# All eight gates of the first attention computed between the compression units, and its up product among the later attention maps

## The chip, the cores and the metric

One Trainium2 chip, one of its cores. The engines are TensorE (PE; its weight loads are shown as PEld), VectorE (DVE), ScalarE (ACT), GpSimd (POOL) and SyncE (SP, which only issues transfers). The metric is the device time of one execution in microseconds. All arithmetic is float32, done on TensorE as three products of a high and a low half (high x high, high x low, low x high).

## The reference

Two blocks follow each other on 512 tokens of width 1024. The change lies in the first block:

```python
h = rmsnorm(x, norm_mix)
(qa, ka, va, qb, kc, vc, ksl, vsl, kw, vw, g_nsa, g_a, g_b) = split(h @ w_in)
y_a = swa_sink_attention(heads(qa), heads(ka), heads(va), attn_sinks, table_a)   # window of 128
k_cmp, v_cmp = compress(kc, pos_k, w1_k, w2_k), compress(vc, pos_v, w1_v, w2_v)  # gelu(blocks @ w1) @ w2
y_b = nsa_attention(heads(qb), k_cmp, v_cmp, ..., sigmoid(g_nsa), table_b)
merged = sigmoid(g_a) * (y_a @ w_up_a) + sigmoid(g_b) * (y_b @ w_up_b)
x = x + merged @ w_out
```

A feed-forward block with a causal convolution, a norm, and a second block with three more attentions follow. They are the same before and after.

## The kernel before

Activations stand transposed, 128 features by 512 tokens to a tile; `HHI`/`HLO` hold the normed input's two halves, `BHI`/`BLO` 24 tiles for everything between, `X` the residual, `PS` the eight PSUM banks.

All weights come as one stream of units of 128 x 1024 floats (512 KB), in the order of `_PLAN` (L41). Each unit goes through two buffers, c % 2: SP loads `RAW` once POOL is done with the unit two before (L408 to 410); ScalarE copies it to `WHI` (`stream`, L449) once TensorE has finished the unit two before (`unit_used`); POOL subtracts to `WLO` (L435); TensorE waits for that (`arrive`) and does the unit's matmuls (`three`, L1347 to 1349).

The stages in question, in order of time:

- *proj, vtok* (13 and 4 units): projections, and the values of all tokens, in banks 4 to 7.
- *cmp* (8 units, about 121.7 to 156.7): VectorE builds the compression blocks for keys and then for values in `PB` (L924), ScalarE copies them to a high half (L538) and VectorE subtracts the low half (L928). TensorE multiplies each with four units, 12 matmuls of 256 columns to a unit, into banks 2 and 3; ScalarE applies Gelu. In the same stretch ScalarE makes the values' high half and the gates of the second attention (L543, L545), and VectorE prepares angles, of which ScalarE takes Sin (L550, L551).
- *attention ab* (about 156.7 to 322.7): 24 maps. The first eight (y 0 to 7) are the windowed heads y_a, the other sixteen, two to a head, are y_b. All engines run a pipeline over the maps i: TensorE does the scores of map i + 2, the transposes of map i (`turn`, L1480) and the values of map i - 1; VectorE adds bias and finds the maximum (L988), normalises (L1023) and makes low halves (L898); ScalarE does exponentials (L608) and high halves (L591, L623). Finished heads lie in tiles 0 to 7 (`y_lo` counts them). Heads alternate between banks 6 and 7.
- *merge* (24 units, about 322.7 to 460): for each of eight output tiles a unit for gate a, one for gate b, and one that holds the tile's columns of w_up_a and w_up_b (four sub-blocks each). VectorE scales the gate banks by `RSTD` (L860), ScalarE takes the sigmoid (L646), VectorE multiplies with the up products (L1099), adds (L1102), and the sum's two halves become the input of *wout*. Tiles 2 to 7 run in a hardware loop of three turns.

`RSTD` stands in `PB`, the residual input in `X` is not touched before *wout* adds to it.

Of the kernel before, what the change touches and what calls it, by code (L numbers as in the profile page):

```python
# [22 lines left out]
P = 128  # L23
# [17 lines left out]
_PLAN = [("proj", 13), ("vtok", 4), ("cmp", 8), ("merge", 24), ("wout", 8), ("ffn", 2 * NF),  # L41
# [3 lines left out]
for _n, _c in _PLAN:  # L45
    UNIT[_n] = NU
    NU += _c

# [34 lines left out]
def build(nc, t, out):  # L83
    from contextlib import ExitStack
    ctx = ExitStack()
    with ctx:
# [82 lines left out]
        SCALED = dict(proj=0, merge=11, ffn=27, z=27 + 2 * NF)  # L169
# [229 lines left out]
        def _(sp):  # L399
# [7 lines left out]
            with sp.Fori(1, NU // 2) as i:  # L407
# [31 lines left out]
        def _(act):  # L439
# [94 lines left out]
            act.wait_ge(n_rstd, 1)  # L534
            for c in range(4):
                if c in (1, 2):
                    act.wait_ge(cb_built, c)
                    act.activation(cat(0, 10 + 4 * c, 4), PB[:, 0:2048], ACT.Copy).then_inc(cb_hi, 1)  # L538
                if c == 3:
                    used(u + 3)  # L540
                    vh = cat(0, V_AT, 3).rearrange("p (t n) -> p t n", t=NT)
                    for tk in range(NT):
                        act.activation(vh[:, tk, :], PS[:, 4 + tk, 0:384], ACT.Copy, scale=RT[:, tk:tk + 1]).then_inc(v_hi, 1)  # L543
                    for tk in range(NT):
                        ins = act.activation(GATE[:, tk, :], PS[:, 4 + tk, 384:408], ACT.Sigmoid, scale=RT[:, tk:tk + 1])  # L545
                    ins.then_inc(v_hi, 1)
                stream(u + c + 2)

            act.wait_ge(ang_ready, 1)
            act.activation(COS[:, :, 16:32], COS[:, :, 16:32], ACT.Sin)  # L550
            act.activation(SIN[:, :, 16:32], SIN[:, :, 16:32], ACT.Sin).then_inc(sin_ready, 1)  # L551
            u = UNIT["cmp"]
            for c in range(8):
# [5 lines left out]
                act.dma_start(BCMP[:, c, :], bias_c[c]).then_inc(ld_cmp, 16)  # L559
                if c % 4 == 3:  # L560
                    used(u + c)
                    w = c // 4
                    act.activation(FX[:, 6, 256 * w:256 * w + 256], PS[:, 2 + w, 0:256], ACT.Gelu_apprx_tanh).then_inc(gelu_done, 1)


            def attention(name):
                maps, pts = GROUP[name]
                A = ATT[name]
                for i in range(-1, len(maps) + 2):
                    if name == "ab" and i == 1:  # L570
                        act.wait_ge(gelu_t, 1)
                        act.activation(FX[:, 7, :], PS[:, 5, :], ACT.Copy).then_inc(gelu_copied, 1)
# [20 lines left out]
                    if i + 1 < len(maps):  # L593
# [45 lines left out]
            def merge(i):  # L639
                for s in range(2):  # L640
                    for e in range(2):
                        c = u + 3 * s + e
                        act.wait_ge(scaled, 4 * i + (SCALED["merge"] + 2 * s + e + 1))
                        if not isinstance(i, int):
                            act.wait_ge(merge_dve, 8 * i + (4 * s - 8 + 2 + 1))
                        act.activation(FX[:, 2 * e + s, :], PS[:, 4 * s + e, :], ACT.Sigmoid).then_inc(merge_act, 1)  # L646
                        stream(c + 2, 6, i)
                    c = u + 3 * s + 2
                    stream(c + 2, 6, i)
                    act.wait_ge(merge_dve, 8 * i + (4 * s + 3))  # L650
                    dst = hi(14 + s) if isinstance(i, int) else \
                        BHI[:, bass.ds(2 * i + (14 + s), 1), :].rearrange("p a b -> p (a b)")
                    act.activation(dst, FX[:, 4 + s, :], ACT.Copy).then_inc(merge_act, 1)
            merge(0)
            with act.Fori(1, 4) as i:
                merge(i)
# [179 lines left out]
        def _(dve):  # L836
# [78 lines left out]
            for w in range(2):  # L915
                if w:
                    dve.wait_ge(cb_lo, 1)
# [8 lines left out]
                ins.then_inc(cb_built, 1)  # L926
                dve.wait_ge(cb_hi, w + 1)
                dve.tensor_tensor(cat(1, 14 + 4 * w, 4), PB[:, 0:2048], cat(0, 14 + 4 * w, 4).bitcast(F),  # L928
                                  ALU.subtract).then_inc(cb_lo, 1)
            dve.wait_ge(cb_built, 2)  # L930
            link(dve.memset(FX[:, 0, :], 0.0))

# [7 lines left out]
            for dst, shift in ((COS, 0.25), (SIN, 0.0)):  # L940
# [8 lines left out]
            dve.memset(SS[:, :], 1.0).then_inc(ang_ready, 1)  # L949
            vh, vl = [cat(w, V_AT, 3).rearrange("p (t n) -> p t n", t=NT) for w in (0, 1)]  # L950
            for tk in range(NT):
                dve.wait_ge(v_hi, NT + 1)
                dve.scalar_tensor_tensor(out=vl[:, tk, :], in0=PS[:, 4 + tk, 0:384], scalar=RT[:, tk:tk + 1],
# [827 lines left out]
```

## Time and profile before

| | us |
|---|---|
| median of 3 runs | 1277.34 (1276.98 to 1282.07) |
| the profiled execution | 1285.66 |
| its span, first to last instruction | 1283.9 |
| compression stage, 121.7 to 156.7 | 35.0 |
| attention ab, 156.7 to 322.7 | 166.0 |
| merge, 322.7 to 460.0 | 137.3 |

The stages' bounds are TensorE's: the first matmul of one kind after the last of another. Times below count from the span's start. A matmul's end is modelled, so that busy times of TensorE overlap somewhat; start times of consecutive matmuls give the real rate. TensorE's clock has two levels, 1.2 and 2.4 GHz; the granted clock is a share of the higher.

### The profile page before, as it was taken

What the parts mean: (1) busy time and instruction counts of PE and PEld (TensorE: products, weight loads), DVE (VectorE), ACT (ScalarE), POOL (GpSimd) and SP (SyncE); (2) the same over time, 40 slices, a digit from 0 to 9 for tenths busy, and PEclk for the clock granted to TensorE, in tenths of its full rate; (3) what the DMA queues carried; (4) which work ended last, traced back from release to release, by engine and by line L of the source; (5) the groups of instructions that cost most, each with busy time, mean ns of one, the idle gap of its engine ahead of it and who ended that gap; (6) DMA issues with size and microseconds to landing.
All of it is one profiled execution on the core that took longest, in us unless ns stands there. A gap on an engine that the chain in (4) does not pass through costs nothing.

```text
span 1283.9 us, 16253 instructions
## 1 busy us (share of the span) xinstructions
PE 1150.7 (90%) x5378; PEld 963.0 (75%) x5378; DVE 681.5 (53%) x1486; ACT 555.4 (43%) x1138; POOL 386.7 (30%) x170
## 2 busy tenths in 40 slices
PE   6997689999999999999999999998987886655889
PEld 4776678888888877888888888886876775555777
DVE  4427477878233356455555432241767377677851
ACT  5224486666322234444444433243334355534631
POOL 2244600000344443444444444344443300010012
PEclk9989777999999999999999999898998966866999
DMA  5452410000122222222222232232221200000003
GB/s 181 99 169 68 153 50 20 26 17 9 66 98 92 91 96 81 99 98 98 98 98 98 98 132 99 86 110 99 87 94 50 99 1 0 1 33 16 2 17 115
DMA packets 32273, 97.68 MB, mean 76 GB/s; under 512 B 5547, under 2 KB 7723, under 8 KB 32043
## 3 DMA queue, kind: packets, MB, share of 16 engines
q1 hardware_dynamic: 23420, 84.45, 19.1%
q10 hardware_dynamic: 8800, 12.54, 3.2%
q8 instruction: 31, 0.51, 0.2%
q14 instruction: 22, 0.18, 0.0%
HBM read 94.74 MB, written 5.61 MB: 78 GB/s over the span
## 4 chain that ended last, share of the span: by engine, by line
issue 61%; POOL 14%; PE 13%; DVE 7%; ACT 2%; DMA 1%; POOLq 1%; ACTq 0%; DVEq 0%
POOL WLO L435 14%; PE PS L1347 4%; PE PS L1348 3%; PE PS L1349 3%; DVE BLO L898 1%; PE PS L1480 1%; DVE PB L988 1%; DVE PB L1023 1%; PE PS L1609 1%; DMA X<-xT 1%; DVE PB L1085 1%; ACT PB L608 1%; DVE HLO L1260 0%; DVE BLO L1260 0%; POOLq L431 0%
## 5 line engine op out<-in xcount | busy, mean ns | idle before, releaser
L435 POOL TENSOR_TENSOR WLO<-RAW,WHI 128x1024 fp32r<-128x1024 f32 x158 | 384.4, 2433 | 885.8 <-ACT WHI L449 885.6
L449 ACT ACTIVATE WHI<-RAW 128x1024 fp32r<-128x1024 f32 x160 | 169.1, 1057 | 358.2 <-PE PS L1349 331.8
L1347 PE MATMUL PS<-HHI,WHI 128*128 128x512 f32 x648 | 257.7, 398 | 17.0 <-DVE HLO L876 9.2
L1348 PE MATMUL PS<-HLO,WHI 128*128 128x512 f32 x648 | 255.1, 394 | 0.0
L1349 PE MATMUL PS<-HHI,WLO 128*128 128x512 f32 x648 | 255.1, 394 | 0.0
L1347 PEld LDWEIGHTS PS<-HHI,WHI 128*128 128x128 f32 x648 | 123.6, 191 | 46.0 <-issue 15.2
L1347 PE MATMUL PS<-BHI,WHI 128*128 128x512 f32 x368 | 144.7, 393 | 1.3 <-DVE BLO L898 1.0
L1349 PE MATMUL PS<-BHI,WLO 128*128 128x512 f32 x368 | 144.2, 392 | 0.0
L1348 PE MATMUL PS<-BLO,WHI 128*128 128x512 f32 x368 | 144.1, 392 | 0.0
L1348 PEld LDWEIGHTS PS<-HLO,WHI 128*128 128x128 f32 x648 | 123.8, 191 | 26.5 <-issue 0.8
L1349 PEld LDWEIGHTS PS<-HHI,WLO 128*128 128x128 f32 x648 | 123.4, 190 | 26.1
L1347 PE MATMUL PS<-BHI 128*128 128x256 f32 (+10 forms) x316 | 113.7, 361 | 23.6 <-ACT PB L608 9.7
L860 DVE TENSOR_TENSOR PS<-PS,PB 128x512 f32<-128x512 f32 x71 | 49.5, 697 | 139.5 <-PE PS L1349 138.3
L898 DVE TENSOR_TENSOR BLO<-PS,BHI 128x256 fp32r<-128x256 f32 (+4 forms) x196 | 89.8, 511 | 37.6 <-ACT BHI L513 14.5
L1348 PE MATMUL PS<-BLO,BHI 128*128 128x256 f32 (+10 forms) x316 | 106.5, 337 | 0.0
L1349 PE MATMUL PS<-BHI,BLO 128*128 128x256 f32 (+10 forms) x316 | 106.2, 336 | 0.0
L608 ACT ACTIVATE PB<-PB,ST 128x256 f32<-128x256 f32 (+2 forms) x192 | 95.3, 499 | 17.3 <-DVE ST L988 15.4
L1347 PEld LDWEIGHTS PS<-BHI 128*128 128x128 f32 (+2 forms) x316 | 68.1, 216 | 33.5 <-DVE ST L988 11.0
L1480 PE MATMUL PS<-IDN,PB 128*128 128x128 f32 x368 | 67.4, 326 | 21.6 <-DVE BLO L898 14.5
L1347 PEld LDWEIGHTS PS<-BHI,WHI 128*128 128x128 f32 x368 | 69.8, 190 | 17.0 <-DVE BLO L898 1.5
L1349 PEld LDWEIGHTS PS<-BHI,WLO 128*128 128x128 f32 x368 | 69.6, 189 | 14.7
L1348 PEld LDWEIGHTS PS<-BLO,WHI 128*128 128x128 f32 x368 | 69.8, 190 | 14.2
(230 smaller groups left out, 1662.0 us busy)
## 6 DMA issues: line engine op xcount, KB each, us to landing
RAW<-wstream SPq DMA_DIRECT2D x160, 512.0 KB, 3.2
X<-xT ACTq DMA_DIRECT2D x4, 512.0 KB, 9.7
bias_b<-bias_rows ACTq DMA_DIRECT2D x2, 1024.0 KB
FX<-bias_b ACTq DMA_DIRECT2D x8, 256.0 KB, 2.6
outT<-X ACTq DMA_DIRECT2D x8, 256.0 KB, 2.5
bias_a<-bias_rows ACTq DMA_DIRECT2D x1, 1024.0 KB
FX<-bias_a ACTq DMA_DIRECT2D x8, 128.0 KB, 2.0
FX<-memT ACTq DMA_DIRECT2D x1, 1024.0 KB, 4.9
```

Source lines behind the costliest of these rows:

```text
L435: pool.tensor_tensor(WLO[:, s, :], RAW[:, s, :], WHI[:, s, :].bitcast(F), ALU.subtract).then_inc(split_lo, 1)
L449: act.activation(WHI[:, c % 2, :], RAW[:, c % 2, :], ACT.Copy).then_inc(split_hi, 1)
L608: ins = act.activation(dst, src, ACT.Exp, bias=stat(m, NMAX)[:, q:q + 1], scale=sc, accum_out=stat(m, SUM)[:, q:q + 1])
L860: dve.tensor_tensor(PS[:, bank, :], PS[:, bank, :], RSTD, ALU.mult).then_inc(scaled, 1)
L898: return dve.tensor_tensor(dst_lo, src, dst_hi.bitcast(F), ALU.subtract)
L988: ins = dve.tensor_tensor_reduce(prob_of(m, q), PS[:, b, o:o + nk], bias_of(m, q), -m["scale"], init, ALU.add, ALU.min, stat(m, NMAX)[:, q ...
L1023: ins = dve.tensor_scalar(ap, ap, w, None, ALU.mult)
L1085: dve.reciprocal(YSQ, YSQ).then_inc(dm_rin, 1)
L1347: pe.matmul(dst, a[0], b[0], start=first, stop=False, **kw)
L1348: pe.matmul(dst, a[0], b[1], start=False, stop=False, **kw)
L1349: return pe.matmul(dst, a[1], b[0], start=False, stop=last, **kw)
L1480: ins = pe.transpose(PS[:, 3 + b, o + j * P:o + (j + 1) * P], pr[:, p0:p0 + P], IDN[:, :])
```

## The change

The eight gate-a units leave the merge. They alternate with the eight compression units (stage `gc`): gate n, compression n. Each gate has a bank of its own from `GA_BANK`, the compression keeps bank 2 for both of its halves. VectorE writes the scaled gate into `X[:, n]`, ScalarE takes the sigmoid there. Hence `X`'s tiles have to be loaded again from the input, in the merge on ScalarE's queue, before *wout*.

The product y_a @ w_up_a is regrouped to four units (`ua`, two output tiles to a unit) and computed in eight halves of 12 matmuls, at attention steps i = 10, 12, ... 22 and 23, between scores and transposes, into the bank of the pair 6 and 7 that is free at that time (the last into bank 2); VectorE multiplies it with the gate in `X`. The gates b of the first two tiles are computed at the end of the attention. The merge keeps two gates b and one unit of w_up_b for each pair of tiles, written out instead of looped. SP's loads are written out too, since the order of units no longer is that of the array.

On ScalarE the order around *vtok* changes: the last value unit's weights are converted ahead of the compression blocks, and the values' high half ahead of the second set of blocks; Sin and one Gelu (for both halves) stand at the end of `gc`. On VectorE the values' low half stands ahead of the second set's low half, the angles are interleaved with the scaling of gates 0 to 2, and the copies of the sine tables move into the merge. The core of the diff:

```diff
-_PLAN = [("proj", 13), ("vtok", 4), ("cmp", 8), ("merge", 24), ("wout", 8), ("ffn", 2 * NF),
+GC = [(kind, n) for n in range(8) for kind in ("ga", "cmp")]
+GA_BANK = [0, 1, 5, 3, 4, 5, 3, 4]
+UA_FILL = {**{10 + 2 * n: n for n in range(7)}, 23: 7}
+_PLAN = [("proj", 13), ("vtok", 4), ("gc", 16), ("ua", 4), ("merge", 12), ("wout", 8), ("ffn", 2 * NF),
...
@@ -532,35 +564,44 @@
             for c in range(4):
-                if c in (1, 2):
-                    act.wait_ge(cb_built, c)
-                    act.activation(cat(0, 10 + 4 * c, 4), PB[:, 0:2048], ACT.Copy).then_inc(cb_hi, 1)
-                if c == 3:
-                    used(u + 3)
...
+                if c == 2:
+                    blocks_high(0)
                 stream(u + c + 2)
...
+            ins.then_inc(v_hi, 1)
+            blocks_high(1)
+
+            def gate_a(n):
+                act.wait_ge(ga_done, n + 1)
+                act.activation(X[:, n, :], X[:, n, :], ACT.Sigmoid).then_inc(ga_sig, 1)
+
+            u = UNIT["gc"]
+            for c in range(16):
                 stream(u + c + 2)
...
+                if c and GC[c - 1][0] == "ga":
+                    gate_a(GC[c - 1][1])
+            act.wait_ge(ang_ready, 1)
+            act.activation(COS[:, :, 16:32], COS[:, :, 16:32], ACT.Sin)
+            act.activation(SIN[:, :, 16:32], SIN[:, :, 16:32], ACT.Sin).then_inc(sin_ready, 1)
+            act.activation(FX[:, 6, :], PS[:, 2, :], ACT.Gelu_apprx_tanh).then_inc(gelu_done, 1)
...
+                    if name == "ab" and UA_FILL.get(i - 1, 0) % 2:
+                        stream(UNIT["ua"] + UA_FILL[i - 1] // 2 + 2)
...
@@ -636,24 +679,17 @@
+                for e in range(2):
+                    act.wait_ge(merge_dve, 6 * j + 3 + e)
+                    act.activation(hi(14 + 2 * j + e), FX[:, 4 + 2 * e + s, :], ACT.Copy).then_inc(merge_act, 1)
+                    act.dma_start(X[:, 2 * j + e, :], t["xT"][:, 2 * j + e, :]).then_inc(ld_xr, 16)
...
@@ -924,9 +960,34 @@
+            def gate_a(n, c):
+                dve.wait_ge(unit_used, c + 1)
+                dve.tensor_tensor(X[:, n, :], PS[:, GA_BANK[n], :], RSTD, ALU.mult).then_inc(ga_done, 1)
...
+            blocks(0)
+            blocks_low(0)
+            dve.wait_ge(cb_lo, 1)
+            blocks(1)
...
+                dve.wait_ge(v_hi, NT + 1)
...
+            blocks_low(1)
             dve.wait_ge(cb_built, 2)
             link(dve.memset(FX[:, 0, :], 0.0))
+            gate_a_in_gc(0)
...
+                    if name == "ab" and i - 1 in UA_FILL:
+                        n = UA_FILL[i - 1]
...
+                        dve.tensor_tensor(X[:, n, :], PS[:, ua_bank(n), :], X[:, n, :], ALU.mult).then_inc(ua_done, 1)
...
@@ -1087,28 +1150,29 @@
+                for e in range(2):
+                    dve.wait_ge(merge_dve, 6 * j + 1 + e)
+                    dve.tensor_tensor(FX[:, 4 + 2 * e + s, :], FX[:, 4 + 2 * e + s, :], X[:, 2 * j + e, :],
+                                      ALU.add).then_inc(merge_dve, 1)
...
+            dve.wait_ge(ld_xr, 16 * KT)
             residual("wout", 1, x1_done, 1)
...
@@ -1417,26 +1482,36 @@
+            for c, (kind, n) in enumerate(GC):
+                if kind == "ga":
+                    if n == 2:
+                        pe.wait_ge(v_lo, 4)
+                        pe.wait_ge(v_hi, 5)
+                    if n >= 5:
+                        pe.wait_ge(ga_done, n - 2)
+                    gate_a(n, u + c)
+                    continue
...
                     if 0 <= i + 2 < len(maps):
                         scores(A, maps[i + 2])
+                    if name == "ab":
+                        filler(A, i)
                     if 0 <= i < len(maps) and maps[i].get("mode") != "hold":
                         turn(A, maps[i])
...
+                    if n == 7:
+                        pe.wait_ge(A["biased"], ab[-1]["g1"])
+                    else:
+                        pe.wait_ge(A["y_lo"], 8 + n)
+                    half = 4 * (n % 2)
+                    unit_T(c, ua_bank(n), lambda j: (hi(j - half), lo(j - half)),
+                           subs=range(half, half + 4)).then_inc(unit_used if n % 2 else ua_half, 1)
+                if i == len(ab):
+                    gate_b(0, 0)
...
-                  {0: (merge_dve, 26), 6: (merge_dve, 28), 7: (merge_dve, 32)})
+                  {0: (merge_dve, 18), 6: (merge_dve, 23), 7: (merge_dve, 24)})
```

## Rows read from the trace of the kernel before

**Rows 1.** Stretch, length, busy PE, PEld, DVE, ACT, POOL (instructions), clock, DMA, GB/s.
```profile
121.70:156.70 35.00, 19.32 (x97) 17.65 (x96) 16.00 (x25) 17.58 (x24) 20.61 (x9) 0.71 0.39 131
156.70:207.00 50.30, 46.18 (x260) 41.75 (x260) 36.56 (x161) 37.66 (x146) 4.19 (x2) 0.70 0.14 45
207.00:222.00 15.00, 14.30 (x90) 12.56 (x89) 12.28 (x55) 11.10 (x40) 0.00 (x0) 0.87 0.07 20
222.00:322.70 100.70, 96.10 (x630) 84.32 (x630) 80.24 (x328) 65.58 (x229) 0.00 (x0) 0.97 0.06 17
322.70:460.00 137.30, 136.25 (x602) 112.28 (x601) 48.64 (x50) 40.17 (x50) 57.48 (x24) 1.00 0.27 92
```
**Rows 2.** Timeline of TensorE in the merge: start, duration, instruction; two matmuls, three apart.
```profile
331.11 0.39 PE L1348 MATMUL PS<-HLO,WHI 128*128 128x512 f32 x1
...
331.79 0.39 PE L1348 MATMUL PS<-HLO,WHI 128*128 128x512 f32 x1
```

**Rows 3.** Timeline of TensorE: starts after gaps, in brackets idle before and its releaser.
```profile
65.47 0.77 PE L1347 MATMUL PS<-HHI,WHI 128*128 128x512 f32 x1 [3.51 <-POOL WLO L435]
...
117.01 0.45 PE L1347 MATMUL PS<-WHI,HHI 128*128 128x408 f32 x1 [2.55 <-POOL WLO L435]
...
143.93 0.36 PE L1347 MATMUL PS<-WHI,BHI 128*128 128x256 f32 x1 [1.30 <-POOL WLO L435]
...
145.31 0.28 PE L1349 MATMUL PS<-WHI,BLO 128*128 128x256 f32 x1
...
151.78 0.39 PE L1347 MATMUL PS<-WHI,BHI 128*128 128x256 f32 x1 [3.44 <-POOL WLO L435]
...
153.23 0.42 PE L1348 MATMUL PS<-WLO,BHI 128*128 128x256 f32 x1
...
512.92 0.50 PE L1347 MATMUL PS<-HHI,WHI 128*128 128x512 f32 x1 [2.73 <-POOL WLO L435]
```

**Rows 4.** Timeline of ScalarE from proj to the compression stage.
```profile
73.86 1.06 ACT L449 ACTIVATE WHI<-RAW 128x1024 fp32r<-128x1024 f32 x1 [8.50 <-PE PS L1349]
...
110.52 1.92 ACT L538 ACTIVATE BHI<-PB 128x2048 fp32r<-128x2048 f32 x1 [3.90 <-DVE PB L924]
...
123.64 1.98 ACT L543 ACTIVATE BHI<-PS,RT 128x384 fp32r<-128x384 f32 x4
...
127.60 1.07 ACT L449 ACTIVATE WHI<-RAW 128x1024 fp32r<-128x1024 f32 x1
```

**Rows 5.** POOL's and VectorE's timeline, POOL's line 435 (min/median/max ns), the stream's transfers.
```profile
113.46 3.50 POOL L435 TENSOR_TENSOR WLO<-RAW,WHI 128x1024 fp32r<-128x1024 f32 x1 [3.78 <-ACT WHI L449]
...
112.47 2.29 DVE L928 TENSOR_TENSOR BLO<-PB,BHI 128x2048 fp32r<-128x2048 f32 x1 [1.98 <-ACT BHI L538]
114.80 6.04 DVE L924 TENSOR_TENSOR PB<-FX,CL 64x496 f32<-64x496 f32 x4
...
L435 POOL TENSOR_TENSOR WLO<-RAW,WHI x158: 2341/2397/4688, 19.7 to 1271.0; 128x1024 fp32r<-128x1024 f32 x158
...
RAW<-wstream SPq DMA_DIRECT2D x160, 512.0 KB, 3.2
```

**Rows 6.** Timeline of ScalarE at the start of the attention.
```profile
158.98 1.28 ACT L599 ACT_TABLE_LOAD   x1
160.28 0.29 ACT L599 ACTIVATE ST<-RW,ST 128x1 f32<-128x1 f32 x1
```

**Rows 7.** Timeline of TensorE in the attention: transposes of an odd map, and before the last.
```profile
264.17 1.22 PE L1480 MATMUL PS<-IDN,PB 128*128 128x128 f32 x8 [0.25 <-DVE BLO L898]
...
313.06 0.41 PE L1480 MATMUL PS<-IDN,PB 128*128 128x128 f32 x2 [1.54 <-DVE BLO L898]
```

**Rows 8.** End of the merge: VectorE's products, line 1102 (min/median/max ns), TensorE's next start.
```profile
453.80 1.29 DVE L1099 TENSOR_TENSOR FX<-PS,FX 128x512 f32<-128x512 f32 x2 [4.95 <-PE PS L1349]
...
L1102 DVE TENSOR_TENSOR FX<-FX x8: 2305/2666/2826, 340.6 to 455.1; 128x512 f32<-128x512 f32 x8
...
459.36 0.50 PE L1347 MATMUL PS<-BHI,WHI 128*128 128x512 f32 x1 [1.05 <-DVE BLO L898]
```

More of the change, by code:

```diff
@@ L167, in build @@
             ("sq", "acc", "tot", "rin", "rstd", "hi", "lo", "scaled")]
-        SCALED = dict(proj=0, merge=11, ffn=27, z=27 + 2 * NF)
+        SCALED = dict(proj=0, merge=11, ffn=19, z=19 + 2 * NF)
+        ga_done, ga_sig, ua_half, ua_done, ld_xr = [sem(s) for s in ("ga_done", "ga_sig", "ua_half", "ua_done", "ld_xr")]
         spread, mem_sq = sem("spread"), sem("mem_sq")
@@ L405, in _ @@
             sp.dma_start(POS[:, :], t["pos"]).then_inc(ld_small, 16)
-            with sp.Fori(1, NU // 2) as i:
+            w = t["wstream"]
+            for c in range(2, UNIT["wout"] + 1):
+                sp.wait_ge(split_lo, c - 1)
+                dst = RAW[:, c % 2, :]
+                halves = dst.rearrange("p (u c) -> p u c", u=2)
+                if c < UNIT["gc"]:
+                    src = w[c]
+                elif c < UNIT["ua"]:
+                    kind, n = GC[c - UNIT["gc"]]
+                    src = w[17 + n] if kind == "cmp" else w[25 + 3 * n]
+                elif c < UNIT["merge"]:
+                    n = 27 + 6 * (c - UNIT["ua"])
+                    dst, src = halves, w[n:n + 4:3, :, 0:512].rearrange("u p c -> p u c")
+                elif c < UNIT["wout"]:
+                    j, e = divmod(c - UNIT["merge"], 3)
+                    n = 27 + 6 * j
+                    if e < 2:
+                        src = w[26 + 3 * (2 * j + e)]
+                    else:
+                        dst, src = halves, w[n:n + 4:3, :, 512:1024].rearrange("u p c -> p u c")
+                else:
+                    src = w[c]
+                sp.dma_start(dst, src).then_inc(raw_loaded[c % 2], 16)
+            with sp.Fori((UNIT["wout"] + 1) // 2, NU // 2) as i:
                 for s in range(2):
@@ L638, in _ @@
             u = UNIT["merge"]
[L639 to L656, printed above, removed]
+            for j in range(4):
+                s = j % 2
+                for e in range(2):
+                    act.wait_ge(scaled, SCALED["merge"] + 2 * j + e + 1)
+                    act.activation(FX[:, 2 * e + s, :], PS[:, 4 * s + e, :], ACT.Sigmoid).then_inc(merge_act, 1)
+                    stream(u + 3 * j + e + 2)
+                stream(u + 3 * j + 4)
+                for e in range(2):
+                    act.wait_ge(merge_dve, 6 * j + 3 + e)
+                    act.activation(hi(14 + 2 * j + e), FX[:, 4 + 2 * e + s, :], ACT.Copy).then_inc(merge_act, 1)
+                    act.dma_start(X[:, 2 * j + e, :], t["xT"][:, 2 * j + e, :]).then_inc(ld_xr, 16)
             def memory_high():
@@ L914, in _, with blocks @@
             link(dve.memset(PB[:, 0:2048], 0.0))
-            for w in range(2):
-                if w:
-                    dve.wait_ge(cb_lo, 1)
+            def blocks(w):
                 for g in range(2):
@@ L948, in _ @@
                 link(dve.tensor_scalar(r, r, -3.1415925, None, ALU.max))
[L949 to L953, printed above, removed]
-                                         in1=vh[:, tk, :].bitcast(F), op0=ALU.mult, op1=ALU.subtract).then_inc(v_lo, 1)
-            dve.wait_ge(sin_ready, 1)
-            link(dve.tensor_copy(COS[:, :, 0:16], COS[:, :, 16:32]))
-            link(dve.tensor_scalar(SIN[:, :, 0:16], SIN[:, :, 16:32], -1.0, None, ALU.mult))
+                if n == 2:
+                    dve.memset(SS[:, :], 1.0).then_inc(ang_ready, 1)
+                gate_a_in_gc(n)
+            for n in range(3, 8):
+                gate_a_in_gc(n)
             def biased(A, m):
@@ L1494, in values @@
                         pe.wait_ge(A["y_hi"], y - 1)
+                if m["first"] and name == "ab" and y > 8:
+                    pe.wait_ge(ua_done, y - 8)
                 pt = pts[m["n"] % 2]
```

154 lines of the change are left out of this document (85 added, 69 removed).

## Prediction

> **What bounds the kernel now.** I began with the table of stretches, since the change moves work between three stages that have different limits. In the merge TensorE is the bound: busy 136.25 of 137.30 us at granted clock 1.00 [rows 1], and its 512-column matmuls start 0.68/3 = 0.227 us apart [rows 2], so a unit of 24 takes 5.44 us. Taking 12 of 24 units out of there is worth 65.3 us. In the compression stage (121.7 to 156.7) TensorE is not the bound: busy 19.32 of 35.00 us at 0.71 [rows 1], and each gap ends on POOL's low half of the next weights [rows 3]. One such unit needs 1.5 us at full clock (143.93 to 145.31, and one spacing [rows 3]), eight need 12, so some 23 us lie open. In the attention two losses show: from 207.0 on 5.3 us of idle and a mean clock near 0.96 [rows 1]. TensorE has nearly the same work after the change; the gain can only come from these open stretches, and a gate put into them costs 5.44 us wherever it stands.
>
> **The change part by part.** Times are on the clock of the profiled execution.
>
> 1. *Last token-value unit.* Today ScalarE stands on the first compression blocks until 110.52 plus 1.92, then converts that unit's weights; POOL runs from 113.46 to 116.96 and TensorE starts at 117.01 after 2.55 us idle [rows 3 to 5]. The new order puts the conversion ahead of the blocks, so the weights are there when the unit before ends. TensorE is 2.8 us earlier, at 118.9 instead of 121.7.
>
> 2. *Gate 0 and its successor.* Gate 0 follows at once to 124.35, the first compression unit to 125.8. Gate 1's weights are late. ScalarE converts the first compression unit's weights from 119.0 to 120.1, does the token values, a table load and the gates (3.96 us today from 123.64 to 127.60 [rows 4]), ending at 124.1, and then the second set of blocks (1.92) to 126.1, as VectorE builds that set until 124.2: its four additions, 6.04 us with one conversion in between today [rows 5], now meet two. Gate 1's conversion runs to 127.2. POOL then meets VectorE's 2.29 us subtraction of the second blocks (126.3 to 128.6): the like pair today made POOL's operation 3.50 instead of 2.40 [rows 5]. Gate 1 starts near 131.0, a gap of 5.2 us. After a gap of 3.51 us the first matmul took 0.77 and the clock was half; after 2.55 and 2.73 the first took 0.45 and 0.50 and it was full [rows 3]. So gate 1 starts at 1.2 GHz: 8.2 us, as the unit from 65.47 to about 73.7, whose end released ScalarE at 73.86, against 5.44 [rows 2 to 4]. It ends at 139.25.
>
> 3. *Gates 2 to 7.* Gate and compression units alternate over two weight buffers, so a gate's weights can be converted only once the gate before has ended: 1.06 on ScalarE, 2.40 on POOL and 0.3 for handovers (113.46 to 117.01 leaves 0.05 behind POOL; an estimate for all three) [rows 4, 5] make 3.8 us. The compression unit fills 1.5 of it. Each pair takes 5.44 + 3.8 + 0.1 of restart = 9.3 us, with 2.3 idle. I keep the clock at full there, since 2.55 and 2.73 kept it and the short units from 143.93 still ran at full after 1.30 idle [rows 3]. Transfers of 3.2 us [rows 5] land within the 9.3. Gate 7 starts at 143.1 + 5 x 9.3 = 189.6 and the last compression unit ends at 196.6. Attention starts **39.9 us later** (bounds 35, gate 1 at full clock and POOL unhindered, and 58, below as a rival). The scaling into X (0.7 each, read from PSUM) and the sigmoid lie beside TensorE's gate; the bank reuse from gate 5 on waits two gates back.
>
> 4. *Start of the attention.* The two Sin and the Gelu now stand behind the last conversion on ScalarE, each with a table load of 1.28, then Exp's load. 1.06 + 0.6 + 1.28 + 0.5 + 1.28 + 0.6 + 1.28 = 6.6 us from the last compression unit to the first exponential; today from 156.7, where the last compression unit ends, to 160.28: 3.5 [rows 6]. Queued behind: the transposes of Gelu on TensorE, and the first maps' exponentials. **+3.1** (0 to 5: the next matmuls ran at half clock today, so part may come back).
>
> 5. *Eight halves of the first up product in the attention.* 8 x 12 x 0.227 = 21.8 us more on TensorE. What can hide them is idle and low clock from their first place on, at about 222: 4.6 us idle, of which 1.54 in one place before the last turns, and in a pair of maps the waits on VectorE's low half before the odd map's transposes, of which 0.25 is the row [rows 1, 7]. The clock of 0.97 over 100.7 us is 6 us at half, 3 lost [rows 1]; and short waits that the modelled matmul ends conceal, some 0.3 a pair, 2 in all (an estimate from the 0.25 row). I take 9.0 hidden: **+12.8**. VectorE is busy 80.24 of 100.70 [rows 1]; its eight products of 0.7 fit. Bounds: 6 (part of the half-clock stretch before 222 is gained as well) and 31 (nothing hidden, and each of four new conversions on POOL, none in today's row for this stretch [rows 1], holds VectorE 2.4).
>    On that last point: additions of two SBUF operands beside POOL's conversions take 2.67 us [rows 8] where a product with a PSUM operand runs 1.29 for two. The Trainium skill (SBUF — State Buffer, "Who interferes with whom") says that VectorE and GpSimd take a shared port pair in turn, with full blocking, also for some single-input VectorE modes such as tensor_scalar; the 2.67 agrees. By that rule the attention's scalings would be blocked by the four conversions; at 2.4 each the sum would be 9.6 us worse, were VectorE the bound there.
>
> 6. *Merge.* Twelve units are left: **-65.3**. X is loaded again by eight transfers of 256 KB on ScalarE's queue; they follow each tile's high copy and end before the first output tile is added, one unit later. The sine copies lie in VectorE's free time.
>
> 7. *End of the merge.* The last two tiles finish together: two products (1.29), two additions, the first behind POOL (up to 2.67 [rows 8]), two low halves. TensorE has six of eight sub-products to do (4.1) instead of seven, so the idle before 459.36, 1.05 [rows 8], becomes about 1.7: **+0.7** (0 to 3).
>
> **Sum:** 39.9 + 3.1 + 12.8 - 65.3 + 0.7 = -8.8. Against the profiled execution's own 1285.66 that is 1276.9. That execution ran 8.3 above the median of 1277.34; carried over, the forecast is **1268.5 us**.
>
> **Rivals.**
> - *The clock falls in every gap between gates (slower).* Gates 2 to 7 would each take 8.2 instead of 5.44: 6 x 2.76 = 16.6, giving 1285. For it: after 3.44 us idle the clock fell within one short unit, and the two gaps that kept it were single ones [rows 3]. Against: the gaps here are 2.3. It decides if a stretched handover on POOL or VectorE brings the gaps from the 2.55 and 2.73 that kept the clock to the 3.44 and 3.51 that cost it. Chance 0.12.
> - *Nothing is hidden in the attention (no change).* If the maps are bound by the chain TensorE, ScalarE, VectorE and the filler simply lengthens that chain, 9.0 us come back: 1277.5. For: a filler stands ahead of the even map's transposes, where the rows show no long wait. Against: delaying these gives VectorE the lead that the odd map lacks. Chance 0.2.
> - *More is hidden (faster).* TensorE's clock is 0.70 from 156.7 to 207.0 [rows 1]; entering the attention warm might save 5 there, gate 1 starting at full clock 2.8: 1260. Chance 0.17.
> - *The interleave does not work as drawn.* ScalarE serves in order; if VectorE's sine chain holds gate 1's or 2's scaling, ScalarE stands on it with the next conversion queued behind, one or two gaps grow by some 3 us, to 1274. Chance 0.08.
>
> **How the numbers follow.** The forecast has 0.43, with its own range 1262 to 1274. About 0.5% (6.4 us) is what a measurement of this kernel can tell from no change: faster is below 1270.9, slower above 1283.7. Three quarters of the forecast and the whole of the third rival are faster, 0.49; the slow rival and the top of the second give 0.14 slower; the rest, 0.37, is the same. The range 1257 to 1282 takes in all but the slow rival and the lower part of the fast one, so some 0.2 is left out.
>
> **What would show it.** Right: gates begin 9.3 us apart with idle of about 2.3 ended by POOL and clock 1.00; the first scores near 196; the attention 182 us long in place of 166; merge stretch of 12 units without idle but for some 1.7 at its end. Wrong: first matmuls of 0.77 at the gates, odd maps' turns still waiting on VectorE beside fillers, VectorE operations of over 2 us in the attention, or an idle TensorE before gate 1 well over 5 us.

## The result, and the profile after

The changed kernel takes 1288.40 us (median of 11 runs, 1283.54 to 1292.08), the kernel before beside it 1279.11 (11 runs, 1276.98 to 1282.07). The ratio is 1.0073, with a 95% interval of 1.0059 to 1.0088: slower by 9.3 us, where 1268.5 and faster was forecast, and outside the range of 1257 to 1282.

| | before | after |
|---|---|---|
| median, us | 1279.11 | 1288.40 |
| profiled execution, its span, us | 1285.66, 1283.9 | 1291.76, 1290.0 |
| mean granted clock of TensorE | 0.917 | 0.921 |

The two profiled executions stand 6.1 apart, less than the medians, since before's lies 6.6 above its median and after's 3.4 above. The traces are read at points that both kernels have:

| point in the program | before, us | after, us | later by | forecast |
|---|---|---|---|---|
| first scores of the attention | 156.74 | 200.62 | 43.9 | 39.9 |
| first values on the compressed keys (ninth map) | 225.72 | 269.26 | 43.5 | 43.0 |
| first output projection | 459.36 | 463.39 | 4.0 | -8.8 |
| first feed-forward unit | 512.92 | 517.73 | 4.8 | -8.8 |
| end of the span | 1283.9 | 1290.0 | 6.1 | -8.8 |

So of the 14.9 us between forecast and trace, 4.0 arise up to the first scores, 3.5 are given back in the first eight maps, 12.3 arise between the ninth map and the output projection, and the last 2.1 behind it, where the code is the same. The stretches of after answer to [rows 1]. The columns are start and end, length, busy time of PE, PEld, DVE, ACT and POOL with their instructions, TensorE's granted clock, DMA share and GB/s; the first three stretches end at the first two points of the table and where the merge's gates begin (388.67), the fourth at the first output projection, and two slices of 10 us follow:

```profile
121.00:200.62 79.62, 61.05 (x276) 50.44 (x274) 22.85 (x32) 23.28 (x28) 35.78 (x16) 0.89 0.32 106
200.62:269.26 68.64, 59.15 (x370) 52.68 (x370) 52.39 (x226) 55.85 (x201) 4.60 (x2) 0.83 0.12 36
269.26:388.67 119.41, 112.36 (x693) 97.03 (x693) 81.69 (x326) 65.41 (x222) 7.99 (x4) 0.97 0.09 27
388.67:463.39 74.72, 72.66 (x321) 58.84 (x319) 29.66 (x34) 23.51 (x30) 31.92 (x13) 1.00 0.33 110
160.00:170.00 10.00, 7.97 (x31) 6.55 (x32) 0.60 (x1) 2.04 (x3) 4.35 (x2) 0.83 0.34 109
170.00:180.00 10.00, 7.70 (x43) 6.57 (x41) 0.78 (x2) 3.15 (x4) 4.74 (x2) 1.00 0.30 105
```

**The gates.** TensorE's starts after gaps, in the timeline of after (start, duration, instruction, in brackets the idle time before and what ended it); these are gates 1 to 5, and answer to [rows 3]:

```profile
129.74 0.80 PE L1412 MATMUL PS<-HHI,WHI 128*128 128x512 f32 x1 [4.95 <-POOL WLO L467]
...
141.72 0.61 PE L1412 MATMUL PS<-HHI,WHI 128*128 128x512 f32 x1 [2.32 <-POOL WLO L467]
...
152.65 0.50 PE L1412 MATMUL PS<-HHI,WHI 128*128 128x512 f32 x1 [2.21 <-POOL WLO L467]
...
162.03 0.52 PE L1412 MATMUL PS<-HHI,WHI 128*128 128x512 f32 x1 [2.21 <-POOL WLO L467]
...
173.09 0.47 PE L1412 MATMUL PS<-HHI,WHI 128*128 128x512 f32 x1 [2.30 <-POOL WLO L467]
```

The gaps are the forecast 2.3, and 4.95 ahead of gate 1 where 5.2 was forecast. The starts are not 9.3 apart but 10.9, 9.4, 11.1, and then 9.4 and 11.0. From gate 2 on a gate takes 7.15 us and the next 5.55, in turn, and the two slices shown have a clock of 0.83 (gate 4) and 1.00 (gate 5).

**The attention with a filler.** Two maps, one even and one odd, make a period. First before, where the even map's transposes start at 257.79 and the next even map's at 271.59, 13.80 later; VectorE's first bias addition of the pair, and TensorE's start of the odd map's transposes:

```profile
259.25 0.43 DVE L988 CUSTOM_DVE_ANT_0 PB<-PS,FX 128x256 f32<-128x256 f32 x1 [2.19 <-PE PS L1480]
```

```profile
263.51 0.41 PE L1480 MATMUL PS<-IDN,PB 128*128 128x128 f32 x2 [0.32 <-DVE BLO L898]
```

The same places of after, with a filler (290.96 to 293.82) ahead of the even map's transposes; the next even map's begin at 311.01, 17.19 later. TensorE:

```profile
293.82 0.38 PE L1559 MATMUL PS<-IDN,PB 128*128 128x128 f32 x2
...
300.07 0.41 PE L1559 MATMUL PS<-IDN,PB 128*128 128x128 f32 x2 [0.93 <-DVE BLO L934]
```

VectorE, from its wait to the low halves that release the odd map (line 1108 is the new product of gate and up product):

```profile
295.21 0.42 DVE L1043 CUSTOM_DVE_ANT_0 PB<-PS,FX 128x256 f32<-128x256 f32 x1 [4.98 <-PE PS L1559]
...
297.72 1.27 DVE L1078 TENSOR_SCALAR PB<-PB,ST 128x256 f32<-128x256 f32 x4
298.91 0.68 DVE L1108 TENSOR_TENSOR X<-PS,X 128x512 f32<-128x512 f32 x1
299.51 2.42 DVE L934 TENSOR_TENSOR BLO<-PS,BHI 128x256 fp32r<-128x256 f32 x5
```

VectorE stands still for the whole filler, 4.98 against 2.19: its bias addition writes the probability buffer that the even map's transposes still have to read, and waits for these in the program (L1022). It is not given a lead, it loses 2.8 us; and then the product's 0.6 (298.91 to 299.51) stands ahead of the low halves, so the odd map's transposes wait 0.93 in place of 0.32. The period grew by 3.4 us for a filler of 2.9.

**Ends and starts.** The other gaps of TensorE that the forecast spoke of, in the timeline of after: the first transposes of the attention, the merge's first product with w_up_b, the first output projection and the first feed-forward unit.

```profile
211.06 1.75 PE L1559 MATMUL PS<-IDN,PB 128*128 128x128 f32 x7 [1.58 <-DVE PB L1078]
...
402.51 0.47 PE L1412 MATMUL PS<-BHI,WHI 128*128 128x512 f32 x1 [0.76 <-POOL WLO L467]
...
463.39 0.50 PE L1412 MATMUL PS<-BHI,WHI 128*128 128x512 f32 x1 [1.31 <-DVE BLO L934]
...
517.73 0.79 PE L1412 MATMUL PS<-HHI,WHI 128*128 128x512 f32 x1 [2.73 <-POOL WLO L467]
```

### The profile page after: what moved, and what is told of

It reads as the page before. It is cut to its first block, busy times and chain, and to the rows that moved or that the text cites. A ratio compares the mean times of both kernels' runs of the same rounds, so it can differ in the third digit from the quotient of the medians.

```text
span 1290.0 us, 15990 instructions
## 1 busy us (share of the span) xinstructions
PE 1148.2 (89%) x5378; PEld 957.1 (74%) x5378; DVE 675.5 (52%) x1486; ACT 554.5 (43%) x1137; POOL 388.0 (30%) x170
## 4 chain that ended last, share of the span: by engine, by line
issue 62%; POOL 14%; PE 13%; DVE 7%; ACT 2%; DMA 1%; POOLq 1%; ACTq 0%; DVEq 0%
POOL WLO L467 14%; PE PS L1412 4%; PE PS L1414 3%; PE PS L1413 3%; DVE BLO L934 1%; PE PS L1559 1%; DVE PB L1043 1%; DVE PB L1078 1%; PE PS L1710 1%; DMA X<-xT 1%; DVE PB L1148 1%; ACT PB L649 1%; DVE HLO L1325 0%; DVE BLO L1325 0%; POOLq L463 0%
## 5 line engine op out<-in xcount | busy, mean ns | idle before, releaser
L1412 PE MATMUL PS<-HHI,WHI 128*128 128x512 f32 x648 | 261.5, 404 | 35.7 <-POOL WLO L467 25.0
L1413 PE MATMUL PS<-HLO,WHI 128*128 128x512 f32 x648 | 258.4, 399 | 0.0
L1414 PE MATMUL PS<-HHI,WLO 128*128 128x512 f32 x648 | 258.0, 398 | 0.0
L896 DVE TENSOR_TENSOR PS<-PS,PB 128x512 f32<-128x512 f32 x63 | 43.9, 697 | 114.5 <-PE PS L1414 113.2
L1559 PEld LDWEIGHTS PS<-IDN,PB 128*128 128x128 f32 x368 | 48.7, 163 | 45.0 <-issue 35.6
L632 ACT ACTIVATE BHI<-PS 128x256 fp32r<-128x256 f32 (+3 forms) x144 | 51.3, 420 | 70.4 <-PE PS L1554 48.4
```

The lines of the kernel that those rows point to most:

```text
L632: ins = act.activation(*turned_aps(m, pt, q, 0), ACT.Copy)
L896: dve.tensor_tensor(PS[:, bank, :], PS[:, bank, :], RSTD, ALU.mult).then_inc(scaled, 1)
L1412: pe.matmul(dst, a[0], b[0], start=first, stop=False, **kw)
L1413: pe.matmul(dst, a[0], b[1], start=False, stop=False, **kw)
L1414: return pe.matmul(dst, a[1], b[0], start=False, stop=last, **kw)
L1559: ins = pe.transpose(PS[:, 3 + b, o + j * P:o + (j + 1) * P], pr[:, p0:p0 + P], IDN[:, :])
```

## The experiments

**Theory 1:** a filler in the attention hides nothing, since it only shifts the chain TensorE, VectorE, TensorE, and the product's place costs some more. **Theory 2:** the gates lose the clock in every second gap. **Theory 3:** ScalarE's order makes the gap ahead of gate 1. **Rivals:** TensorE is the bound in the attention wherever the filler stands, or the loss lies elsewhere (the conversions on POOL in the attention, the start of the attention). Undoing the suspected causes one at a time came first.

**Filler behind the transposes.** The eight halves stand behind the even map's transposes, so that VectorE's next map can start.

```
-                    if name == "ab":
-                        filler(A, i)
                     if 0 <= i < len(maps) and maps[i].get("mode") != "hold":
                         turn(A, maps[i])
+                    if name == "ab":
+                        filler(A, i)
```

> One part moved: the half up product stands behind the transposes of the even map instead of ahead of them. Theory 1 (the loop through the even map's transposes): VectorE writes map i + 2's biased scores into the buffer that map i's transposes read, so everything ahead of these transposes lengthens the loop; behind them the half product lies in the wait for the odd map. A pair of maps falls from 17.2 us to about 15.4, seven pairs give 12 us: about 1276 us. Rival (TensorE is the bound, 2.9 us each wherever they stand): no change, 1288.

Measured: 1285.00 (1282.11 to 1289.69), 1.0045 of before [1.0029, 1.0060]. The wait is gone; the even map's transposes of two neighbouring periods, with VectorE's start between them:

```profile
326.61 0.44 PE L1559 MATMUL PS<-IDN,PB 128*128 128x128 f32 x2
...
342.15 0.44 PE L1559 MATMUL PS<-IDN,PB 128*128 128x128 f32 x2
```

```profile
328.06 0.42 DVE L1043 CUSTOM_DVE_ANT_0 PB<-PS,FX 128x256 f32<-128x256 f32 x1 [2.20 <-PE PS L1559]
```

VectorE waits 2.20 as before the change, and this period is 15.54 in place of 17.19: 1.7 us, of which eight would be 13. But the stage gave only 4 (269.26 to 388.67 was 119.4, here 115.5). TensorE now shows no idle there (as far as modelled ends let one see), and its clock fell to 0.81 to 0.85 in three slices of 10 us that follow each other, as

```profile
290.00:300.00 10.00, 10.00 (x50) 8.48 (x49) 6.16 (x28) 6.87 (x23) 0.83 (x1) 0.83 0.00 0
300.00:310.00 10.00, 10.00 (x63) 8.66 (x62) 5.75 (x22) 4.31 (x14) 1.55 (x1) 0.85 0.25 82
```

So the wait was as Theory 1 has it, but the expected time of 1276 was missed by 9.

**Product behind the low halves.** VectorE multiplies gate and up product after the low halves that TensorE waits for.

```
-                    if name == "ab" and i - 1 in UA_FILL:
-                        ... dve.tensor_tensor(X[:, n, :], PS[:, ua_bank(n), :], X[:, n, :], ALU.mult)
                     ... low halves of map i - 1
+                    if name == "ab" and i - 1 in UA_FILL:
+                        ... dve.tensor_tensor(X[:, n, :], PS[:, ua_bank(n), :], X[:, n, :], ALU.mult)
```

> One part moved: VectorE's product of up product and gate (0.68 us) stands behind the low halves of the even map instead of ahead of them; the filler stays where it is. Theory 1: these low halves release the odd map's transposes, whose wait falls by 0.6 us a pair, 4 us in all: 1284. Rival (TensorE bound): no change, 1288.

Measured: 1284.50 (1282.58 to 1291.99), 1.0039 [1.0023, 1.0056], as expected. The odd map's transposes wait 0.32 to 0.34 again, and the period is 16.80 in place of 17.19:

```profile
285.05 0.41 PE L1559 MATMUL PS<-IDN,PB 128*128 128x128 f32 x2 [0.32 <-DVE BLO L934]
...
301.85 0.41 PE L1559 MATMUL PS<-IDN,PB 128*128 128x128 f32 x2 [0.34 <-DVE BLO L934]
```

**Matmuls between the gates.** Eight matmuls of 512 columns, into a bank that nobody reads, behind the compression units 1 to 6.

```
+                if n == 1:
+                    pe.wait_ge(v_lo, 4)
+                    pe.wait_ge(v_hi, 5)
+                if 1 <= n < 7:
+                    for j in range(8):
+                        pe.matmul(PS[:, 6, :], HHI[:, j, 0:P], HHI[:, j, :], start=True, stop=True)
```

> Added: eight matmuls of 512 columns of no use behind each of the compression units 1 to 6, into a bank that is free there, so that TensorE works in the gaps of 2.3 us. Theory 2 (the gaps cost the clock in every second gate, 7.15 instead of 5.5 us): gates 2 to 7 all take about 5.5 us, three times 1.7 less: 1283. Rival (the half clock comes from elsewhere, from transfers or from the weights): gates 2, 4 and 6 stay at 7.15 and the time stays at 1288 or rises by what the matmuls delay.

Measured: 1284.74 (1277.24 to 1288.98), 1.0025 [0.9999, 1.0050]. The gaps are filled and the gates stand 9.4 to 9.5 apart, every one of them 5.5 to 5.6 long:

```profile
136.10 0.47 PE L1412 MATMUL PS<-HHI,WHI 128*128 128x512 f32 x1 [0.51 <-POOL WLO L467]
...
145.51 0.50 PE L1412 MATMUL PS<-HHI,WHI 128*128 128x512 f32 x1 [0.42 <-POOL WLO L467]
```

From gate 1's start to the first scores it takes 66.3 us (124.22 to 190.51) where after took 70.9 (129.74 to 200.62). That the gaps bring the half clock in every second gate, and that filling them gives 4.6 us back, is shown by the trace. The median is 3.7 below after, and 1.7 above the 1283 expected.

**Second blocks later.** ScalarE converts gate 1's weights before the second set of compression blocks.

```
             ins.then_inc(v_hi, 1)
-            blocks_high(1)
...
             for c in range(16):
                 stream(u + c + 2)
                 if c == 0:
+                    blocks_high(1)
```

> One part moved: ScalarE makes the second set of blocks behind gate 1's weight conversion instead of ahead of it. Theory 3 (ScalarE's order makes the gap of 4.95 us before gate 1): the gap falls to about 2.5 to 3 us, gate 1 starts at full clock or nearly: 2 to 5 us less, 1284 to 1286. Rival (POOL's meeting with VectorE makes it, or the clock stays at half): 1287 to 1288.

Measured: 1286.68 (1279.87 to 1291.35), 1.0057 [1.0036, 1.0078]. The gap ahead of gate 1 is 2.22 in place of 4.95:

```profile
121.03 0.80 PE L1412 MATMUL PS<-HHI,WHI 128*128 128x512 f32 x1 [2.22 <-POOL WLO L467]
...
132.04 0.47 PE L1412 MATMUL PS<-HHI,WHI 128*128 128x512 f32 x1 [2.32 <-POOL WLO L467]
```

The time is 0.7 us above the range that was expected: the gap is won and no more, since gate 1 begins at half clock all the same, behind a gap of 2.22, and gate 2 behind one of 2.32 does not. Gates 1, 3, 5 and 7 lose clock here, where in after it was 1, 2, 4 and 6. In the next kernel, whose code is the same up to this point, gate 1 ran at full clock behind the same gap:

```profile
120.59 0.50 PE L1412 MATMUL PS<-HHI,WHI 128*128 128x512 f32 x1 [2.22 <-POOL WLO L467]
```

So the length of the gap alone doesn't decide it.

**The four together.** No new edit: the four diffs above in one kernel.

> The four edits tried one by one, together: the filler behind the even map's turn, the product behind the low halves, eight 512-column matmuls of no use behind each of the units 1 to 6 of the compression, and the second half of the weight blocks after the first gate's conversion. If each acts where it was seen to act (attention stage 119.4 to about 115.4 us, the gates 4.6 us shorter, the gap ahead of the first gate 2.7 us shorter), the time is 1288.4 - 4.0 - 4.6 - 2.7 = 1277, within 3 us of the kernel before: even with the waits and the clock mended the change gains nothing, because the filler's 21.8 us of matmuls lie on the path. Rival: the cost sits elsewhere and the gains don't add up, 1283 to 1286.

Measured: 1276.68 (1273.03 to 1280.72), 0.9966 [0.9937, 0.9995], as the three theories add up (1277), and a little below before.

**Up product behind the attention.** The gates stay where the change put them; the eight halves of the up product follow the last map, in banks 2 to 5, and their weights' conversions and VectorE's products follow with them.

```
-UA_FILL = {**{10 + 2 * n: n for n in range(7)}, 23: 7}
+UA_FILL = {}
...
             attention("ab")
+            for n in range(8):
+                ... unit_T(UNIT["ua"] + n // 2, ua_bank(n), ..., subs=range(half, half + 4))
+            gate_b(0, 0)
+            gate_b(0, 1)
```

> The gates stay between the compression units, and all eight halves of the up product go behind the attention, so the attention has no filler. If the fillers hid nothing and cost 24.4 us for 21.8 us of matmuls, the time falls by about 2.6 us, to 1285 to 1287. Rival, as in the sum of the prediction: the attention's waits hid 9 us of them, and the time rises by about 9 us, to 1297.

Measured: 1284.11 (1282.15 to 1289.70), 1.0019 [0.9992, 1.0047]. The rival, with 9 us hidden, is out by 13. The stretches from the ninth map's compressed values to the end of the maps, and to the first output projection, in this kernel:

```profile
266.11:362.98 96.87, 92.65 (x609) 81.39 (x609) 76.62 (x318) 62.13 (x218) 0.00 (x0) 0.96 0.06 17
266.11:456.44 190.33, 184.80 (x1011) 156.48 (x1010) 111.73 (x360) 89.88 (x252) 39.95 (x16) 0.98 0.19 60
```

and before:

```profile
225.72:322.66 96.94, 92.71 (x609) 81.41 (x609) 76.63 (x318) 62.12 (x218) 0.00 (x0) 0.96 0.06 17
225.72:459.36 233.64, 228.36 (x1207) 193.18 (x1206) 124.80 (x368) 102.29 (x268) 57.48 (x24) 0.99 0.18 61
```

The maps alone take what they took. And before's 233.64 less 65.3 for the twelve units that left the merge plus 21.8 of up product would be 190.1 if nothing were hidden: here it is 190.33, with the filler behind the transposes 190.20, with the product late 190.18, with all four edits 190.18. In after it is 194.13. On balance the eight halves hide nothing in any of these places, and as the change put them they cost 3.8 to 4 more than their work. Behind the transposes a period at full clock does hide some, 2.7 us of matmuls (12 at 0.227) for 15.54 - 13.80 = 1.7, about 6 in six periods. But three of these six ran partly at half clock (17.17, 18.76 and 17.21 us), 6.5 over in all, where the maps alone lose 1.8 that way (14.41 and 15.03 in place of 13.80). The last two halves hide nothing (5.4 for 5.4), and 0.76 goes to a wait in the merge that this kernel lacks. With that the gain is gone.

**Matmuls in the first maps.** To the four edits, six matmuls of 512 columns into an unread bank behind the transposes of each of the first eight maps, where the clock was 0.72 to 0.83 in the profiles up to here.

```
                         turn(A, maps[i])
+                    if name == "ab" and 0 <= i < 8:
+                        for j in range(6):
+                            pe.matmul(PS[:, 5, :], HHI[:, j, 0:P], HHI[:, j, :], start=True, stop=True)
```

> The four edits together, and six 512-column matmuls of no use behind the turn of each of the attention's first eight maps. The first maps ran at a mean granted clock of 0.75 to 0.83 and lose 12 to 17 us by it. If that clock is what they lose and the added matmuls (1.36 us at full clock for each map, 10.9 us in all) lie in waits or bring the clock up, the time falls by 3 to 8 us against the four edits alone, to some 1270 to 1274. Rival: the added matmuls lie on TensorE's path, and the time rises by up to 11 us, to 1288.

Measured: 1281.70 (1276.12 to 1292.42), 1.0007 [0.9976, 1.0038]: 5 us above the four edits, though the two ratios' intervals overlap. The median is as the rival has it. In this kernel's profile the first maps took 75.71 us where the four edits took 69.75, although their clock rose from 0.78 to 0.84:

```profile
194.48:270.19 75.71, 70.32 (x419) 61.63 (x418) 52.39 (x226) 55.75 (x201) 4.61 (x2) 0.84 0.11 32
```

The added matmuls cost more than the clock gave. How much more is not sharp, since the same eight maps take 68.64 to 74.16 us in kernels that don't touch them.

**And the two sines earlier.** The same, with the sines at the tenth step (c == 9) of the gates' stretch on ScalarE.

```
+                if c == 9:
+                    act.wait_ge(ang_ready, 1)
+                    ... two activations with Sin
-            act.wait_ge(ang_ready, 1)
-            ... two activations with Sin
             act.activation(FX[:, 6, :], PS[:, 2, :], ACT.Gelu_apprx_tanh)
```

> As the four edits with the added matmuls in the first eight maps, and the two sines moved up ScalarE's queue, behind the ninth unit of the compression, so that one table load lies beside the gates and not between the last unit and the first exponential. If that load and the sines stand on the path to the first exponential, it falls by 1.5 to 2 us against the kernel without the move. Rival: Gelu's load and the transposes set that start anyway, and nothing changes.

Measured: 1281.12 (1276.00 to 1288.93), 1.0006 [0.9978, 1.0034]. From the first scores to the first transposes it is 8.7 us in place of 10.4 (186.48 to 195.20, against 184.58 to 195.02 in the four edits), so the sines and their table load did stand there; the median doesn't show it.

These runs left one question: what keeps the gates 9.4 apart even at full clock. A gate's weights lie in the slot of the gate before; their conversion takes 1.06 on ScalarE and then 2.4 on POOL and can start only when that gate ends.

**Gates' weights in halves.** The changed kernel, with the conversion of the eight gate units alone made in two halves of 512 columns; TensorE starts a gate on the first.

```
+                    act.activation(WHI[:, s, 0:512], RAW[:, s, 0:512], ACT.Copy).then_inc(half_hi, 1)
+                    act.activation(WHI[:, s, 512:1024], RAW[:, s, 512:1024], ACT.Copy).then_inc(split_hi, 1)
...
+                    pool.wait_ge(half_hi, n + 1)
+                    pool.tensor_tensor(WLO[:, s, 0:512], ..., ALU.subtract).then_inc(half_lo, 1)
+                    pool.wait_ge(split_hi, c + 1)
+                    pool.tensor_tensor(WLO[:, s, 512:1024], ..., ALU.subtract).then_inc(split_lo, 1)
...
-                unit_T(c, GA_BANK[n], H).then_inc(unit_used, 1)
+                pe.wait_ge(half_lo, n + 1)
+                for j in range(8):
+                    if j == 4:
+                        arrive(c)
+                    ins = three(PS[:, GA_BANK[n], :], weight(c, j), H(j), j == 0, j == 7)
+                ins.then_inc(unit_used, 1)
```

> The changed kernel, with each gate's weight unit alone converted and handed over in two halves of 512 columns, so that a gate's first four products need only the first half. Between the compression units a gate now waits 2.2 to 2.3 us behind each unit for the whole conversion (1.06 us on ScalarE, 2.4 us on GpSimd, one behind the other), and the gates stand 9.4 or 11.0 us apart. If that handover of the weight slot is what keeps them apart, the wait falls to about 0.4 us, the clock holds, the gates stand about 7.3 us apart, and the time falls by some 6 x (10.2 - 7.3) = 17 us, to about 1271, below the kernel before. Rival: another thing sets the pace (the transfer of the weights, GpSimd's own 4.8 us for two units, ScalarE's queue), the gates stay 9 us apart, and only the clock is won: 1282 to 1285.

Measured: 1274.19 (1269.86 to 1279.71), 0.9947 [0.9921, 0.9973]: 14 us below after, and below before. TensorE's starts of gates 2 to 4:

```profile
137.87 0.47 PE L1433 MATMUL PS<-HHI,WHI 128*128 128x512 f32 x1 [0.80 <-POOL WLO L477]
...
145.73 0.50 PE L1433 MATMUL PS<-HHI,WHI 128*128 128x512 f32 x1 [0.71 <-POOL WLO L477]
...
153.65 0.50 PE L1433 MATMUL PS<-HHI,WHI 128*128 128x512 f32 x1 [0.71 <-POOL WLO L477]
```

and POOL's conversions, two halves for a gate and the whole of a compression unit:

```profile
144.40 1.28 POOL L477 TENSOR_TENSOR WLO<-RAW,WHI 128x512 fp32r<-128x512 f32 x1 [3.07 <-ACT WHI L499]
145.63 1.30 POOL L479 TENSOR_TENSOR WLO<-RAW,WHI 128x512 fp32r<-128x512 f32 x1
146.88 2.41 POOL L466 TENSOR_TENSOR WLO<-RAW,WHI 128x1024 fp32r<-128x1024 f32 x1
```

The wait is 0.7 to 0.8 where 0.4 was expected, the starts 7.9 apart, the clock 1.00. The handover of the slot was the pace of the gates; POOL, with 3 us of idle a period, was not. From gate 1's start to the first scores it takes 57.4 us (127.21 to 184.60) where after took 70.9. Of these 13.5 some 5 are the clock, which filling the gaps gave back as well, and the rest is the shorter wait.

**Halves with the other edits.** The halves, the filler behind the transposes, the product late, the second blocks late; no added matmuls.

> The gates' units in two halves, with the filler behind the even map's turn, the product behind the low halves and the second weight blocks after the first gate's conversion, and no matmuls without use. If the three sums add (17 us for the halves, 4 for the attention, 2.7 for the first gate), 1288 - 24 = 1264. Rival: the pace of the gates is set elsewhere, and it stays near the 1277 of the four edits.

Measured: 1264.55 (6 runs, 1263.84 to 1278.79), 0.9900 [0.9861, 0.9940], as the sum of the parts. The attention starts at 173.70, the gates' stretch runs at full clock, and the rest is the 190 us of above:

```profile
121.00:173.70 52.70, 48.31 (x245) 40.27 (x244) 15.46 (x27) 18.20 (x26) 33.09 (x20) 1.00 0.44 143
```

**And the sines earlier.** The same with the move of the sines shown above.

> The same with the two sines moved up ScalarE's queue, behind the ninth unit of the stretch: 1.7 us less to the first transposes if the table load then lies beside the gates, 1262; rival: the load now delays a conversion that the shorter gaps no longer hide, and nothing is won.

Measured: 1265.61 (6 runs, 1263.05 to 1268.80), 0.9890 [0.9866, 0.9914]. The first transposes come 1.7 us sooner after the first scores (8.7 against 10.4), as before, but the median is no lower than without the move, so no gain can be claimed for it. Its profile also shows that the 190 us are not a constant: from the ninth map to the first output projection it took 194.81, with the later maps at clock 0.90, and the first eight maps 64.70 where the kernel without the move took 71.01. The two are the fastest versions found, 1.0 to 1.1% under the kernel before.

## Why the prediction was wrong, by its steps

- **Bound of the merge, item 6: right.** With 65.3 taken for the twelve units the later stretch comes out within 0.3 us (190.1 worked out, 190.33 with the up product behind the maps), and what is left of the merge runs at clock 1.00. One wait in it was not forecast, 0.76 ahead of its first product with w_up_b.
- **Items 1 and 2: right within 1.3 us.** Gate 1 started at 129.74 (131.0 forecast), after 4.95 (5.2), and took 8.1 (8.2). Gate 1's weights took POOL 3.8 beside VectorE's subtraction (6.19 for two conversions less 2.39 for one alone), 3.5 forecast. That the start itself fits so well is partly luck: in the kernel with matmuls between the gates, whose code is the same up to there, gate 1 started at 124.22, since TensorE's clock between 30 and 100 us was 1.00 there, and 0.90 in after as in before.
- **Item 3, gates 2 to 7: the wait right, the clock wrong.** I kept the clock at full because single gaps of 2.55 and 2.73 had kept it [rows 3]. With the same gap again and again three of the six gates lost 1.6 us, some 5 together; the attention started 43.9 later, not 39.9. It is the slow rival's mechanism at a third of its price. Filling the gaps gave 4.6 back.
- **Item 4, start of the attention: right in its parts.** From the end of the last compression unit to the first exponential 6.7 passed (200.62 to 207.30; 6.6 forecast). The first transposes came 46.2 later than before (211.06 against 164.85), 2.3 more than the first scores. The eight first maps then gave 2.7 of it back, inside the bounds that were set; why is open, as their time differs by 5.5 us between the profiles of kernels with the same code there (below).
- **Item 5, the up product in the attention: this is the step that failed.** 9.0 us were to be hidden. I added up TensorE's idle and low clock over the stretch and took them for cover, and I put a filler ahead of the even map's transposes on the credit side, as a lead for VectorE. The trace shows that VectorE can't use it: it stands 4.98 us on the transposes behind the filler. Hidden was nothing: the stretch from the ninth map to the output projection is 194.13 where 190.1 would be nothing hidden and 181.8 was forecast, so some 4 were lost on top. With the product behind the low halves the stretch is 190.18. Of these 4 us, 0.4 in each of six periods (16.80, from 285.05 to 301.85, in place of 17.19) is the product's place, and 1.6 is clock (the one period with half clock in it took 18.04 in place of 20.05), which can be chance. The rival "nothing is hidden" had the mechanism and 0.2; its price lacked these 4 us.
- **The conversions on POOL within the attention** cost nothing that shows. They took 2.40 each beside VectorE's additions and low halves from PSUM, and the additions kept their 0.42 and 0.69:

```profile
335.05 2.40 POOL L467 TENSOR_TENSOR WLO<-RAW,WHI 128x1024 fp32r<-128x1024 f32 x1 [31.99 <-ACT WHI L481]
```

```profile
336.37 0.42 DVE L1043 CUSTOM_DVE_ANT_0 PB<-PS,FX 128x256 f32<-128x256 f32 x1
...
337.41 0.69 DVE L1043 CUSTOM_DVE_ANT_0 PB<-PS,FX 128x512 f32<-128x512 f32 x1
```

  The Trainium skill (SBUF — State Buffer, "Who interferes with whom") also says that a VectorE instruction with at most one SBUF input, outside the two-port modes, doesn't contend with GpSimd; these rows agree. The scalings that the prediction weighed didn't fall beside a conversion in the rows read, so that half of the rule wasn't tried.
- **Item 7, end of the merge: right.** 1.31 idle ahead of the output projection (1.7 forecast, 1.05 before [rows 8]).
- **Carrying over to the median.** I took 8.3 off for the distance of before's profiled execution from its median. After's lay 3.4 above its own; so 5 of the 20 us between 1268.5 and 1288.4 come from this step, and no stage explains them. (Beside after, before's median was 1279.11 and the distance 6.6.)

By its own sum: 4.0 up to the first scores less 3.5 given back, 12.3 in the attention and merge, 2.1 behind, and 5 from the median make the 19.9 us.

## What to carry to other kernels

Work put into an engine's waits is free only if what ends the wait doesn't come later because of it: before counting idle as cover, follow who waits for the instruction that the filler is put ahead of, and put it behind that one. Where a wait recurs at every unit, cost the handover that makes it (here a slot's conversion of 1.06 and 2.4 us, begun only when the unit before was done): handing it over in halves won 14 us, where filling the gaps won 4. And a gap that kept the clock once is no evidence for the same gap six times in a row.

## What the hardware showed that I had not expected

- **The first matmul doesn't tell the clock of the unit.** Gate 4 of after began with 0.52, like the full-clock gates, and then ran matmuls 0.43 apart, which is the lower level of 1.2 GHz, from 162.37 to 165.77, before it went on 0.23 apart at 2.4 GHz:

```profile
162.37 0.61 PE L1413 MATMUL PS<-HLO,WHI 128*128 128x512 f32 x1
162.78 0.63 PE L1414 MATMUL PS<-HHI,WLO 128*128 128x512 f32 x1
...
166.25 0.39 PE L1414 MATMUL PS<-HHI,WLO 128*128 128x512 f32 x1
166.48 0.39 PE L1412 MATMUL PS<-HHI,WHI 128*128 128x512 f32 x1
```

  After the very same gap of 2.73 the first feed-forward matmul took 0.50 before [rows 3] and 0.79 in after.
- **Half clock without idle.** With the filler behind the transposes TensorE was busy 10.00 of 10.00 us at 0.83, as far as the profile shows (the modelled ends can cover short waits). Such stretches lie elsewhere in each execution: the first eight maps ran at 0.83 in after, 0.76 in the kernel with the halves and the other edits, 0.84 with the sines moved, and the later maps at 0.97, 0.94 and 0.90. What a stretch loses to it is its length times one less its clock. The first eight maps, with the same code, lost 11.7 us in after and 20.8 with the product late, and took 68.64 and 74.16. That is as much as most single edits here were worth. What sets it off was not found.
